# Splits of the next weight units moved among the evictions of an up product, with quarter units at the start and half additions of one row tile

**Profile.** One profiled execution on the slowest core, in us unless ns is written; L12 is line 12 of the kernel. 1 busy time (PEld: TensorE's weight loads), 2 busy tenths in 40 slices (PEclk: granted clock), 3 DMA queues, 4 the chain that ended last, 5 costly groups with the idle time before them and its releaser, 6 DMA issues.

```text
span 1400.6 us, 16675 instructions
## 1 busy us (share of the span) xinstructions
PE 1313.5 (94%) x5973; PEld 1063.9 (76%) x5973; DVE 914.2 (65%) x990; ACT 767.7 (55%) x857; POOL 228.3 (16%) x181
## 2 busy tenths in 40 slices
PE   6999999699999999798999999996899999996997
PEld 5778778678888888577888888886788888883475
DVE  4553354689999999565235744447999999992046
ACT  4744343357777778554346322233677777772145
POOL 0000000123433441200000000002133434311010
PEclk9999999689999999999999999996999999998999
DMA  8221122369999999722233213223899999996431
GB/s 318 91 91 60 61 90 93 121 252 363 385 382 384 381 381 374 300 111 102 69 116 118 93 61 120 79 109 126 314 390 389 371 390 367 369 366 270 183 121 61
DMA packets 53883, 308.84 MB, mean 221 GB/s; under 512 B 10712, under 2 KB 11040, under 8 KB 21312
## 3 DMA queue, kind: packets, MB, share of 16 engines
q1 hardware_dynamic: 37008, 260.13, 48.7%
q0 software_dynamic: 15088, 35.34, 6.9%
q10 hardware_dynamic: 1728, 12.58, 2.2%
HBM read 302.77 MB, written 24.12 MB: 233 GB/s over the span
## 4 chain that ended last, share of the span: by engine, by line
PE 85%; ACT 5%; DVE 4%; DMA 3%; issue 2%; ACTq 0%; DVEq 0%; POOL 0%; SPq 0%; POOLq 0%
PE bank L285 24%; PE bank L287 24%; PE bank L286 24%; PE bank L466 2%; PE bank L795 2%; PE bank L721 2%; PE bank L807 1%; PE bank L868 1%; PE bank L590 1%; ACT WH L359 1%; ACT WH L365 1%; PE bank L760 1%; PE bank L598 1%; PE bank L653 1%; DMA raw<-in_weight_stream 1%
## 5 line engine op out<-in xcount | busy, mean ns | idle before, releaser
L371 DVE TENSOR_TENSOR WL<-raw,WH 128x2048 fp32r<-128x2048 f32 x218 | 494.9, 2286 | 78.9 <-ACT WH L359 77.9
L285 PE MATMUL bank<-WH,XTH 128*128 128x512 f32 x1216 | 491.8, 404 | 18.0 <-issue 6.9
L359 ACT ACTIVATE WH<-raw 128x2048 fp32r<-128x2048 f32 x218 | 416.5, 1917 | 167.4 <-DMA raw<-in_weight_stream 103.1
L287 PE MATMUL bank<-WH,XTL 128*128 128x512 f32 x1216 | 480.2, 395 | 0.0
L286 PE MATMUL bank<-WL,XTH 128*128 128x512 f32 x1216 | 479.1, 394 | 0.0
L285 PEld LDWEIGHTS bank<-WH,XTH 128*128 128x128 f32 x1216 | 232.0, 191 | 68.3 <-issue 13.7
L287 PEld LDWEIGHTS bank<-WH,XTL 128*128 128x128 f32 x1216 | 231.6, 190 | 50.7
L286 PEld LDWEIGHTS bank<-WL,XTH 128*128 128x128 f32 x1216 | 232.5, 191 | 46.9
L375 DVE SCALAR_TENSOR_TENSOR WL<-raw,gain_cols,WH 128x512 fp32r<-128x512 f32 x96 | 64.7, 745 | 71.2 <-ACT WH L365 71.2
L285 PE MATMUL bank<-WH,ATH 128*128 128x512 f32 x256 | 103.5, 404 | 2.9 <-DVE ATL L1659 2.9
L287 PE MATMUL bank<-WH,ATL 128*128 128x512 f32 x256 | 101.0, 395 | 0.0
(11 more groups left out here) (259 smaller groups left out, 1324.3 us busy)
## 6 DMA issues: line engine op xcount, KB each, us to landing
raw<-in_weight_stream SPq DMA_DIRECT2D x242, 1024.0 KB, 6.9
WX<-in_weight_stream ACTq DMA_DIRECT2D x8, 1024.0 KB, 10.5
Y<-y POOLq DMA_DIRECT2D x12, 512.0 KB, 6.5
hn<-HN POOLq DMA_DIRECT2D x8, 512.0 KB, 2.9
WOV<-in_weight_stream ACTq DMA_DIRECT2D x4, 1024.0 KB, 14.9
H<-in_x SPq DMA_DIRECT2D x4, 512.0 KB, 9.5
gain<-in_gains POOLq DMA_DIRECT2D x4, 512.0 KB, 4.3
HN<-y POOLq DMA_DIRECT2D x4, 512.0 KB, 9.3
```

What stands on the lines that cost most here:

```text
L285: pe.matmul(dst, ah, bh, start=start, stop=False)
L287: return pe.matmul(dst, al, bh, start=False, stop=stop)
L359: last = self.eng.activation(WH[:, ss, :], raw[:, rs, :], ACT.Copy)
L371: last = self.eng.tensor_tensor(WL[:, rs, :], raw[:, rs, :], WH[:, ss, :], ALU.subtract)
```

**Starting point.**

| | before |
|---|---|
| median of 3 runs | 1399.13 us (1398.73 to 1400.81) |
| the profiled execution's own time | 1402.41 us |
| its span in the profile | 1400.6 us |
| TensorE busy | 1313.5 us (94%) |
| VectorE busy | 914.2 us (65%) |
| ScalarE busy | 767.7 us (55%) |
| share of the chain that ended last | PE 85%, ACT 5%, DVE 4%, DMA 3% |
| mean granted TensorE clock | 0.965 |

**Reference program.**

```python
def per_layer_embedding(hn, p_i, w_up, w_gate):
    return (p_i @ w_up) * jax.nn.sigmoid(hn @ w_gate)

for i in range(DEPTH):
    hn = rms_norm(h, norm_mix_g[i])
    h = h + (gla_mixer if i % 2 == 0 else sgu_mixer)(hn, ...)
    h = h + hier_moe(rms_norm(h, norm_ffn_g[i]), ...)
    h = h + per_layer_embedding(rms_norm(h, norm_ple_g[i]), p[i], ple_w_up[i], ple_w_gate[i])
return rms_norm(h, final_norm_g)
```

**Modification.**

- `quarter` splits units 0 and 1 in pieces of 512 columns; TensorE waits per piece for the very first row tile, and the transposes of row tile 1 come after half of unit 1. The semaphores' counts are 6 higher from then on (`counted_at`).
- In the step after the last expert both engines now split only up to `UP`, ahead of the overflow's weight loads on ScalarE; before, they split up to `PG + 1` behind those loads.
- ScalarE splits `PG` and `PG + 1` between its copies of the up product, and `PG + 2`, `PG + 3` between the conversions of row tiles 0, 1 and 2. VectorE makes the low parts of `PG` and `PG + 1` before the additions, those of `PG + 2` and `PG + 3` around the reciprocal behind them, and those of `PG + 4`, `PG + 5` one by one between the additions of the second half of the gate product.
- The additions of row tile 0 are done in halves of 512 columns, each with its own wait on TensorE; `low(n, t)` follows directly on the additions of its own row tile.
- In each layer's first expert step VectorE's `gather_low` for expert 1 comes ahead of two splits.

```diff
--- before.py
+++ after.py
@@ -72,6 +72,11 @@
 def unit_of(layer, i, j):
 
     return MOE[layer] + (j if isinstance(i, int) and i == 0 else PER_EXPERT * i - 2 + j)
+
+
+def counted_at(u):
+
+    return u + 7
 
 
 def build(nc, weight_stream, x_in, consts_in, scan_in, small_in, gains_in, ln_in, router_in, wa_in, wgu_in, ws_in,
@@ -366,7 +371,7 @@
                                                        scale=gain_cols[:, g:g + 1])
                     last.then_inc(S["hi_ready"], 1)
                 else:
-                    self.eng.wait_ge(S["hi_ready"], u + 1)
+                    self.eng.wait_ge(S["hi_ready"], counted_at(u))
                     if gain_at(u) is None:
                         last = self.eng.tensor_tensor(WL[:, rs, :], raw[:, rs, :], WH[:, ss, :], ALU.subtract)
                     else:
@@ -376,6 +381,18 @@
                                 out=WL[:, rs, c], in0=raw[:, rs, c], scalar=gain_cols[:, g:g + 1],
                                 in1=WH[:, ss, c], op0=ALU.mult, op1=ALU.subtract)
                     last.then_inc(S["lo_ready"], 1)
+
+            def quarter(self, u, k):
+
+                c = slice(k * 512, (k + 1) * 512)
+                if self.high:
+                    self.eng.wait_ge(raw_loaded[u], 16)
+                    self.eng.activation(WH[:, u, c], raw[:, u, c], ACT.Copy).then_inc(S["hi_ready"], 1)
+                else:
+                    self.eng.wait_ge(S["hi_ready"], 4 * u + k + 1)
+                    self.eng.tensor_tensor(WL[:, u, c], raw[:, u, c], WH[:, u, c], ALU.subtract)\
+                        .then_inc(S["lo_ready"], 1)
+                self.next = u + 1
 
             def turns(self, slot_of):
 
@@ -438,8 +455,9 @@
 
             return HN[:, :, :].rearrange("p b d -> p (b d)") if t == 2 else Y2[:, t % 3, :]
 
-        def wait_combined(eng, layer, t):
-            eng.wait_ge(S["combined"], 8 * layer + 2 * t + 2)
+        def wait_combined(eng, layer, t, half=1):
+
+            eng.wait_ge(S["combined"], 10 * layer + (2 * half + 2 if t == 0 else 2 * t + 4))
 
         def overflow(eng, layer, body):
 
@@ -452,9 +470,10 @@
 
         @block.tensor
         def _(pe):
-            def transpose_tile(n, t, source):
+            def transpose_tile(n, t, source, ready=lambda half: None):
 
                 for half in range(2):
+                    ready(half)
                     if n == 0:
                         bank = ps[4 + 2 * (t % 2) + half]
                         if t >= 2:
@@ -477,7 +496,7 @@
                 for half in range(2):
                     u = u0 + half
                     s, r = u % SPLIT, u % RAW
-                    pe.wait_ge(S["lo_ready"], u + 1)
+                    pe.wait_ge(S["lo_ready"], counted_at(u))
                     if half == 0:
                         pe.wait_ge(S["xt_lo"], 8 * n_xt + 8)
                     for j in range(4):
@@ -499,12 +518,17 @@
                 for half in range(2):
                     u = u0 + half
                     s, r = u % SPLIT, u % RAW
-                    if t == 0:
-                        pe.wait_ge(S["lo_ready"], u + 1)
+                    first = u0 == V0 and t == 0
+                    if t == 0 and not first:
+                        pe.wait_ge(S["lo_ready"], counted_at(u))
                     pe.wait_ge(S["xt_lo"], 8 * n_xt + 2 * t + half + 1)
-                    if half == 1 and middle:
+                    if half == 1 and middle and not first:
                         middle()
                     for k in range(4):
+                        if first:
+                            if half == 1 and k == 2:
+                                middle()
+                            pe.wait_ge(S["lo_ready"], 4 * u + k + 1)
                         kk, c = 4 * half + k, slice(k * 512, (k + 1) * 512)
                         last = mm3(pe, out_bank[:, :], XTH[:, kk, rows], XTL[:, kk, rows], WH[:, s, c], WL[:, r, c],
                                    half == 0 and k == 0, half == 1 and k == 3)
@@ -741,7 +765,7 @@
                             for half in range(2):
                                 j = 2 * which + half
                                 s, r = (s0 + j) % SPLIT, (s0 + j) % RAW
-                                pe.wait_ge(S["lo_ready"], u(j) + 1)
+                                pe.wait_ge(S["lo_ready"], counted_at(u(j)))
                                 for k in range(4):
                                     c = slice(k * 512, (k + 1) * 512)
                                     kk = 4 * half + k
@@ -811,8 +835,10 @@
             def ple(layer, n_xt, after_next):
 
                 def transpose_combined(t):
-                    wait_combined(pe, layer, t)
-                    transpose_tile(n_xt, t, residual)
+                    if t:
+                        wait_combined(pe, layer, t)
+                    transpose_tile(n_xt, t, residual,
+                                   (lambda half: wait_combined(pe, layer, 0, half)) if t == 0 else lambda half: None)
 
                 def up(c, t):
                     u = UP[layer]
@@ -832,7 +858,7 @@
                         last.then_inc(S["up_done"], 1)
 
                 pe.wait_ge(S["pt_lo"], layer + 1)
-                pe.wait_ge(S["lo_ready"], UP[layer] + 1)
+                pe.wait_ge(S["lo_ready"], counted_at(UP[layer]))
                 for c in range(2):
                     for t in range(NT):
                         up(c, t)
@@ -933,12 +959,15 @@
                 act.activation(root[:, m, :], square_sum[:, m, :], ACT.Sqrt, bias=EPS, scale=1.0 / D)\
                     .then_inc(S["rms_ready"], 1)
 
+            def high_half(n, t, half):
+                act.wait_ge(S["xt_pe"], 8 * n + 2 * t + half + 1)
+                src = ps[(4 + 2 * (t % 2) if n == 0 else 5 if n == 1 else 4) + half][:, :].rearrange("p (k s) -> p k s", k=4)
+                act.activation(XTH[:, 4 * half:4 * half + 4, t * P:(t + 1) * P], src, ACT.Copy)\
+                    .then_inc(S["xt_hi"], 1)
+
             def high(n, t):
                 for half in range(2):
-                    act.wait_ge(S["xt_pe"], 8 * n + 2 * t + half + 1)
-                    src = ps[(4 + 2 * (t % 2) if n == 0 else 5 if n == 1 else 4) + half][:, :].rearrange("p (k s) -> p k s", k=4)
-                    act.activation(XTH[:, 4 * half:4 * half + 4, t * P:(t + 1) * P], src, ACT.Copy)\
-                        .then_inc(S["xt_hi"], 1)
+                    high_half(n, t, half)
 
             def tile_out(name, u0, j, body):
 
@@ -961,10 +990,15 @@
                 tile_root(0, t)
 
             first_root(0)
-            high(0, 0)
-            split.to(0)
+            split.quarter(0, 0)
+            split.quarter(0, 1)
+            high_half(0, 0, 0)
+            split.quarter(0, 2)
+            high_half(0, 0, 1)
+            split.quarter(0, 3)
             first_root(1)
-            split.to(1)
+            for k in range(4):
+                split.quarter(1, k)
             high(0, 1)
             first_root(2)
             first_root(3)
@@ -1125,12 +1159,12 @@
                         gather_high(layer, i + 1, (i_slot + 1) % 2)
                     ahead(4, 5)
                     if last_step:
+                        split.to(UP[layer])
 
                         act.wait_ge(S["unit_used"], unit_of(layer, EXPERTS - 1, 3) + 1)
                         with act.If(extra_count(layer) > 0):
                             load_units(0, OV[layer], (0, 1, 2, 3))
                             load_units(0, OV[layer], (4, 5))
-                        split.to(PG[layer] + 1)
                 moe_steps(act, layer, split, step)
 
                 overflow(act, layer, lambda n, v: overflow_act(n, v, layer))
@@ -1203,15 +1237,19 @@
                     act.activation(PU[:, t, c * 512:(c + 1) * 512], ps[t][:, :], ACT.Copy)\
                         .then_inc(S["freed_act"], 1)
 
-                for c in range(2):
-                    for t in range(NT):
-                        up(c, t)
+                for t in range(NT):
+                    up(0, t)
+                    if t % 2:
+                        split.to(PG[layer] + t // 2)
+                for t in range(NT):
+                    up(1, t)
                 warm_sqrt()
                 for t in range(NT):
                     high(n, t)
                     combined_square(t)
+                    if t < 2:
+                        split.to(PG[layer] + 2 + t)
                 batch_root(m)
-                split.to(PG[layer] + AHEAD)
                 act.wait_ge(S["rstd_ready"], rstd_count(m))
                 for j in range(NT):
                     tile_out(f"pg{layer}0", PG[layer], j, gate_out(0))
@@ -1308,13 +1346,16 @@
                 dve.scalar_tensor_tensor(out=HN[:, t % 2, :], in0=H[:, t, :], scalar=rstd[:, m, t:t + 1],
                                          in1=gain[:, :], op0=ALU.mult, op1=ALU.mult).then_inc(S["rows_ready"], 1)
 
+            def low_half(n, t, half):
```

(55 more changed lines are left out.)

**Outcome.** Run time went down by 1.2%.

| | before | after |
|---|---|---|
| median | 1399.52 us (1398.73 to 1400.81, 4 runs) | 1381.53 us (1380.72 to 1383.66, 4 runs) |
| span in the profile | 1400.6 us | 1378.9 us |
| TensorE busy | 1313.5 us | 1306.6 us |
| mean granted TensorE clock | 0.965 | 0.972 |

The ratio is 0.9875 (0.9862 to 0.9889), and the medians are 18.0 us apart. The two profiled executions are 21.7 us apart, since the one of before (1402.41 us) was 2.9 us slower than its median and the one of after (1380.72 us) 0.8 us faster.

The account below looks back on a forecast made before the run. Where the change acts, TensorE standing still behind splits on VectorE and ScalarE was taken to bound the kernel. Terms: 2.9 + 5.5 + 6 + 2.5 - 1 + 0.8 = 16.7 us, hence 1382.5 us, range 1376 to 1390.

Parts of the forecast that it names:

- Gate product of layer 0: Layer 0's gate product: half of the low splits between additions moves behind, transposes keep the clock, sigmoid wait goes; 6 us gained.
- Overflow round of layer 1: Layer 1's overflow product, idle 8.81 us behind a copy waiting for splits: weights issued about 2 us later; 2.5 of 5 gained.
- Layer 0 from the last expert to the gate product: Layer 0 behind its experts: earlier output copy, row tile 0 in halves with its low part ahead; counted as 5.5 us.
- the copy's term: Layer 0, last expert's output copy: no longer held back by low splits for the gate product, about 3.5 us earlier.
- Start: Kernel start: with quarters, two of four steps no longer precede the first product matmul; about 12.3 instead of 15.19, gain 2.9.
- Additions of layer 1: Layer 1's additions behind the overflow: they start later, behind two splits; a loss of 1 us.
- Wait for the sigmoid in layer 1: Layer 1, TensorE's wait on the sigmoid: it goes, giving 0.8 us.
- The forecast way to a slower end: Both layers: splits amid evictions hold banks and the combine, late overflow weights lengthen the idle; about 1403 us, slower 0.03.

**Why the prediction was right, and which of its terms were not.**

The prediction was 1382.5 us (1376 to 1390); the kernel took 1381.53, against 1399.52 before. The main cause is the one that it named: TensorE stood still behind low splits, VectorE's making of the second part of each weight unit, and these now come later and one at a time. Two places carry most of the gain, 7.5 us at layer 0's gate product and 6.9 us at layer 1's overflow round. That the total came within 1 us is partly luck. The gains in the traces exceed the forecast's sum of 16.7 us by 5.0: two terms were too small by 1.5 and by over 4 us, while a loss was twice as large as forecast and another, of up to 1.7 us, was left out. The medians are only 18.0 us apart, 1.3 more than the forecast, mainly because the traced execution of the kernel before was 2.9 us slower than its median.

- **Gate product of layer 0: forecast 6 us, found 7.5.** Before, a lump of low splits of 5.38 us stood ahead of VectorE's additions for the second half of the columns, and TensorE waited 4.50 us for the first row tile of the next mixer. Split one unit at a time between the additions, the waits there come to 0.56 us. With the lumps alone put back the wait returns to 4.47 us, the stretch grows by 6.3 us, and the kernel takes 1390.74 us instead of 1381.53. This is the largest part of the gain, and the forecast read it from the right row. It also counted the clock: the granted clock was 1.00 while TensorE worked before the wait and 0.50 behind it (639.3 to 642.0 us), so the transposes behind the wait took 1.94 us before and 1.06 after; the forecast had put 0.87 us for the latter, and the shortest groups of eight transposes in these traces take 1.03. Waits make 4.7 of the 7.5 us and the clock behind the wait the rest. The Trainium skill, "TensorE: Matmul & The Clock Gate", Part 1, has an idle array fall to 1.2 GHz from 2.4; the trace agrees, as the matmuls behind the wait stood 0.43 us apart and 0.23 once the granted clock was back at 1.00.
- **Overflow round of layer 1: forecast 2.5 us, found 6.9 up to its first product and 0.9 more behind it.** This is the step that failed most. The forecast held that the overflow's weights would be issued 2 us later, behind a split that now stands ahead of them on ScalarE, and would hold TensorE. They were issued as early as before, 2.08 instead of 1.99 us behind the same transposes, because ScalarE's queue issued them while the split still ran. They did hold TensorE, but for 1.93 us, where it had waited 8.81 us for VectorE. With only the gate splits put back ahead of the round, 4.8 of the 6.9 us were gone and the kernel took 1384.24 us. The other 2 us were not counted at all: before, the one split that the up product needs came only behind six weight issues, after an idle of 5.28 us on ScalarE, and so VectorE's low splits came late too; that this makes the 2 us is read from the traces and not isolated. The first 32 matmuls of the round then took 15.9 us, 0.90 us of a further wait for weights included, at a granted clock of 1.00, instead of 16.8 us at 0.88.
- **Layer 0 from the last expert to the gate product: forecast 5.5 us, found 5.2 at the transposes of row tile 1 (the second 128 rows).** The forecast gave 3.5 us to the earlier output copy and 2.5 to the additions of row tile 0. The copy did come 3.5 us earlier, but its scatter now ran beside the weight stream: it was waited for 5.37 us, at a mean DMA share of 0.50, against 4.18 us at a share of 0.18 before. The first addition came 2.3 us earlier in this trace, and from 0.6 us later to 2.3 us earlier in six traces with the same copy order; with the splits put back ahead of the copy the kernel took 1381.32 us, no change. So the copy's term was too large, and what it is worth stays below what these runs can tell apart. The Trainium skill, "DMA: Bandwidth & Descriptors", section "Issuing engines are not separate DMA queues", says that transfers started by different engines share 16 DMA engines and interleave; the longer wait at the higher share fits that. The other 2.9 us come between the first addition and row tile 1's transposes, 9.7 us instead of 12.6. With whole additions of row tile 0 it was 10.1 us, so most of it belongs to row tile 0's low part, which no longer stands behind an addition that waited for the read back until 593.93.
- **Start: forecast 2.9 us, found 2.6** (1.6 to 3.1 in six traces with the same start). With whole units the first product started at 15.32 us and the kernel took 1384.65. What the start gives reaches the end, since one expert takes 17.8 us in either kernel, whenever it starts.
- **Additions of layer 1: forecast a loss of 1 us, found 2.0** (1.2 to 2.0 in four traces with the same code). VectorE makes the low parts of two gate units until 1317.48, ahead of the first addition. With these splits made before the overflow it took 8.5 instead of 10.4 us from the last matmul of the up product to row tile 1's transposes.
- **Wait for the sigmoid in layer 1: forecast 0.8 us, found 1.1.** TensorE's wait of 0.78 us is gone, and with the gate splits in lumps it is back at 0.81.
- **Left out: the first expert step.** The prediction gave nothing to the earlier low part of expert 1. TensorE's stall of 3.42 us moved to a later unit and became 3.98 us, behind VectorE's bookkeeping of 7.7 us. It cost 1.2 us in the traced execution, of a loss of 1.7 among layer 0's experts. With the old order there alone the kernel took 1379.78 us, the lowest median of all, though the intervals overlap.

The forecast way to a slower end, banks held by splits amid the evictions, did not occur: the up product took TensorE about as long as before in both layers (11.7 and 11.3 us in layer 0).

**What to carry to other kernels.**

Ask of each stall of the bounding engine which instruction of the feeding engine stands last in front of the operand, and move what isn't needed yet behind it, one unit at a time rather than in lumps. Then follow that engine's order on to its next long stretch: a stall that is removed ahead of 7.7 us of bookkeeping comes back behind it. A transfer that starts earlier, like the scatter here, gives part of its lead back if other transfers are then still running.

**What the runs showed of the hardware.**

- ScalarE's queue issued a load at 1246.92 while the activation ahead of it ran from 1246.01 to 1247.92. The other way round, an activation behind six such issues came only after an idle of 5.28 us. The Trainium skill, "PSUM — Partial Sum Buffer", section "Engine vs sequencer instructions", separates instructions of an engine's datapath from those that its sequencer executes; that a DMA issue behaves like the second kind is read from this overlap.
- A stall of the same length with the same code behind it was followed by half clock for a shorter or a longer time, and which of the two it was did not follow the length. Of six stalls of 3.96 to 4.03 us in layer 0 three had a first matmul of 0.50 us behind them and three one of about 0.80; of six of 4.17 to 4.23 us in layer 1 it was two and four. In the 3.6 us behind the stall the granted clock was 0.61 in one execution and 0.50 in another. The slow form cost about 1.4 us, enough to hide or to feign a small gain in a single trace.
- A scatter of the same 128 rows was waited for 3.91 and 4.18 us at a mean DMA share of 0.19 and 0.18, for 5.37 to 5.50 us at 0.50 to 0.52 (five kernels), and once for 7.33 us at 0.43. The weight stream beside it made it slower, but the share alone does not give the time.
